# Multiplying the pooled mixer quarters as float32, with a place of their own for the own tokens

## The edit

- Mixer quarters with j < 2 are no longer split. TensorE multiplies the raw float32 quarter with `y_f`, one float32 tile that takes the place of `yh` and `yl`. Four splits of 92 go, and the four VectorE instructions for `yl`.
- `w_hi` is one tile of eight quarters. Its eighth quarter lies where `own_f` is, and panel PM's last quarter takes place 0 instead (free after pool quarter 0). `own_f` is computed on VectorE before the compressed keys' low parts, no longer after the softmax of group 0. `inv_count` has a place of its own.
- `pooling_product` comes after the first float32 merge quarter; ScalarE makes `y_f` after all four window exponentials.
- The remaining four mixer splits are spread anew: w_lo at turns 6 and 12 of group 0, at 3 and 8 of group 1.
- In the first key product (PKA), the matmuls with x_hi come ahead of those with x_lo within each step k. VectorE makes both remaining w_lo of panel PQ before `keys_lo(1)`.

```diff
-SPLIT = [q for q in ORDER if not whole(q[0])]
+SPLIT = [(n, j) for n, j in ORDER if not whole(n) and not (n in (PAB, PAB + 1) and j < 2)]
...
-        w_hi = [at(f"w_hi{s}", [P, 4, 2 * HALF], U[6 + s], F32R) for s in range(2)]
+        w_hi = at("w_hi", [P, 8, 2 * HALF], U[6], F32R)
+        def hi_at(n, j):
+            if n <= PU:
+                return j
+            if n == PM:
+                return (4, 5, 6, 0)[j]
+            return (4 + j) if (n - PAB) % 2 else (1, 2, 3, 0)[j]
...
@@ ScalarE
             for r in range(GR):
                 win_exponentials(r)
-                if r == 2:
-                    act.wait_ge(y_mm, 1)
-                    gates_tanh(0)
-                    for g in range(4):
-                        nc.scalar.activation(yh[:, g], ps[:, 4, g * P:(g + 1) * P], ACT.Copy, ...
+            act.wait_ge(pooled_done, 1)
+            gates_tanh(0)
+            act.wait_ge(y_mm, 1)
+            for g in range(4):
+                nc.scalar.activation(y_f[:, g], ps[:, 4, g * P:(g + 1) * P], ACT.Copy, ...
...
-            split_mine(mixers[2:4])
+            split_mine(mixers[2:3])
...
-                if i in (3, 5, 7, 9):
-                    split_mine(mixers[(i + 5) // 2:(i + 7) // 2])
+                if i == 6:
+                    split_mine(mixers[3:])
@@ VectorE
-            los(panel(PQ)[2:3])
+            los(panel(PQ)[2:])
             keys_lo(1)
-            los(panel(PQ)[3:])
...
             values_lo(3)
+            dve.wait_ge(own_hi_done, 1)
+            dve.wait_ge(own_lo_done, 1)
+            dve.tensor_tensor(own_f[:], own[:, :, 0, HALO:].bitcast(F32), own[:, :, 1, HALO:].bitcast(F32),
+                              ALU.add).then_inc(own_f_done, 1)
...
-            wait_quarter_free(dve, PM, 3)
-            dve.tensor_tensor(own_f[:], ...).then_inc(own_f_done, 1)
-            for g in range(4):
-                dve.wait_ge(y_hi_done, 4)
-                dve.scalar_tensor_tensor(yl[:, g], ...).then_inc(y_lo_done, 1)
...
-                if 6 <= i < 12:
-                    los(mixers[i - 4:i - 3])
+                if i in (3, 8):
+                    q = 2 + (3, 8).index(i)
+                    los(mixers[q:q + 1])
@@ TensorE
+                parts = [(i, slice(i * P, (i + 1) * P)) for i in range(2)]
+                for c in range(2):
+                    pe.wait_ge(x_hi_done, c + 1 if k == 0 else k + 2)
+                    for i, w in parts:
+                        nc.tensor.matmul(ps[:, 2 * i + c], <w_hi>, x_hi[:, k, src], ...)
+                        nc.tensor.matmul(ps[:, 2 * i + c], <w_lo>, x_hi[:, k, src], ...)
                 for c in range(2):
                     pe.wait_ge(x_lo_done, c + 1 if k == 0 else k + 2)
-                    for i in range(2):
-                        last = three(ps[:, 2 * i + c], <w_hi>, <w_lo>, x_hi[:, k, src], x_lo[:, k, src], ...)
+                    for i, w in parts:
+                        last = nc.tensor.matmul(ps[:, 2 * i + c], <w_hi>, x_lo[:, k, src], ...)
...
-                    if (g, r) == (0, 3):
-                        pooling_product()
                 merge_quarter(2 * g + 1, 0)
+                if g == 0:
+                    pooling_product()
...
-                wait_quarter(n, j)
+                if j < 2:
+                    wait_raw(pe, n, j)
+                else:
+                    wait_quarter(n, j)
                 for s in range(2):
                     k = 2 * (j % 2) + s
-                    a_hi, a_lo = (yh, yl) if j < 2 else (oTh, oTl)
-                    last = three(ps[:, 2 * (j // 2) + h], a_hi[:, k], a_lo[:, k], ...)
+                    if j < 2:
+                        last = nc.tensor.matmul(ps[:, h], y_f[:, k], pan(raw_of(n), n, j, s), start=k == 0, stop=k == 3,
+                                                skip_group_check=True)
+                    else:
+                        last = three(ps[:, 2 + h], oTh[:, k], oTl[:, k], ...)
```

More of the change, by code:

```diff
@@ L172, in build_program @@
         w_lo = [at(f"w_lo{s}", [P, 4, 2 * HALF], SLOTS[s], F32R) for s in range(5)]
-        w_hi = [at(f"w_hi{s}", [P, 4, 2 * HALF], U[6 + s], F32R) for s in range(2)]
+        w_hi = at("w_hi", [P, 8, 2 * HALF], U[6], F32R)
         EARLY = {PKA: ka, PKB: kb, PV: wv}
         def hi_of(n):
-            return EARLY[n][2] if n in EARLY else w_hi[1 if n == PM else 0 if n <= PU else (n - PAB) % 2]
+            return EARLY[n][2] if n in EARLY else w_hi
+        def hi_at(n, j):
[4 more added lines that the diff above has]
+            return (4 + j) if (n - PAB) % 2 else (1, 2, 3, 0)[j]
         def lo_of(n):
@@ L203, in build_program @@
         ql, QL_AT = place("ql", [P, HEADS, P], F32R)
-        yh, YH_AT = place("yh", [P, 4, P], F32R)
-        yl, YL_AT = place("yl", [P, 4, P], F32R)
+        y_f, YH_AT = place("y_f", [P, 4, P])
+        inv_count, _ = place("inv_count_sb", [P, 4, P])
         halo_ok, _ = place("halo_ok_sb", [P, 4, HALO])
@@ L228, in build_program @@
         v_far = at("v_far", [P, FAR_TOKENS], YH_AT)
-        inv_count = at("inv_count_sb", [P, 4, P], YL_AT)
         w_pool = at("w_pool_sb", [P, 4, P], ATT_AT)
@@ L296, in build_program @@
         u_scaled, pool_step, pooled_done = sem("u_scaled"), sem("pool_step"), sem("pooled_done")
-        y_mm, y_hi_done, y_lo_done = sem("y_mm"), sem("y_hi_done"), sem("y_lo_done")
+        y_mm, y_done_f = sem("y_mm"), sem("y_done_f")
         chid_mm, gelu_step, gelu_arg, gelu_tanh, chid_done = (sem("chid_mm"), sem("gelu_step"), sem("gelu_arg"),
@@ L346, in wait_hi_free @@
             elif n == PM:
-                eng.wait_ge(v_mm, TT - FAR)
+                if j < 3:
+                    eng.wait_ge(v_mm, TT - FAR)
+                else:
+                    wait_quarter_free(eng, PU, 0)
             elif n == PAB:
-                wait_quarter_free(eng, PU, j)
+                if j < 3:
+                    wait_quarter_free(eng, PU, j + 1)
+                else:
+                    wait_quarter_free(eng, PM, 3)
             elif n == PAB + 1:
@@ L358, in split_hi @@
             wait_hi_free(eng, n, j)
-            op(hi_of(n)[:, j], raw_of(n)[:, j]).then_inc(hi_done, 1)
+            op(hi_of(n)[:, hi_at(n, j)], raw_of(n)[:, j]).then_inc(hi_done, 1)
         def split_lo(eng, n, j):
             eng.wait_ge(hi_done, split_count(n, j))
-            eng.tensor_tensor(lo_of(n)[:, j], raw_of(n)[:, j], hi_of(n)[:, j].bitcast(F32),
+            eng.tensor_tensor(lo_of(n)[:, j], raw_of(n)[:, j], hi_of(n)[:, hi_at(n, j)].bitcast(F32),
                               ALU.subtract).then_inc(lo_done, 1)
@@ L667, in _ @@
                 win_exponentials(r)
-                if r == 2:
-                    act.wait_ge(y_mm, 1)
-                    gates_tanh(0)
-                    for g in range(4):
-                        nc.scalar.activation(yh[:, g], ps[:, 4, g * P:(g + 1) * P], ACT.Copy,
-                                             scale=cols[:, C_PSC + g:C_PSC + g + 1]).then_inc(y_hi_done, 1)
-            mixers = ORDER[ORDER.index((PAB, 0)):ORDER.index((PO, 0))]
+            act.wait_ge(pooled_done, 1)
+            gates_tanh(0)
+            act.wait_ge(y_mm, 1)
+            for g in range(4):
+                nc.scalar.activation(y_f[:, g], ps[:, 4, g * P:(g + 1) * P], ACT.Copy,
+                                     scale=cols[:, C_PSC + g:C_PSC + g + 1]).then_inc(y_done_f, 1)
+            mixers = SPLIT[SPLIT.index((PAB, 2)):SPLIT.index((PO, 0))]
             for i in range(NB):
@@ L1007, in _ @@
                     win_masked(r + 1)
-            dve.wait_ge(own_hi_done, 1)
-            dve.wait_ge(own_lo_done, 1)
-            wait_quarter_free(dve, PM, 3)
-            dve.tensor_tensor(own_f[:], own[:, :, 0, HALO:].bitcast(F32), own[:, :, 1, HALO:].bitcast(F32),
-                              ALU.add).then_inc(own_f_done, 1)
-            for g in range(4):
-                dve.wait_ge(y_hi_done, 4)
-                dve.scalar_tensor_tensor(yl[:, g], ps[:, 4, g * P:(g + 1) * P], cols[:, C_PSC + g:C_PSC + g + 1],
-                                         yh[:, g].bitcast(F32), ALU.mult, ALU.subtract).then_inc(y_lo_done, 1)
-            mixers = ORDER[ORDER.index((PAB, 0)):ORDER.index((PO, 0))]
+            mixers = SPLIT[SPLIT.index((PAB, 2)):SPLIT.index((PO, 0))]
             for i in range(NB):
@@ L1190, in _ @@
                     wait_quarter(PKA, j)
+                parts = [(i, slice(i * P, (i + 1) * P)) for i in range(2)]
+                for c in range(2):
+                    src = slice(c * HALF, (c + 1) * HALF)
+                    pe.wait_ge(x_hi_done, c + 1 if k == 0 else k + 2)
+                    for i, w in parts:
+                        nc.tensor.matmul(ps[:, 2 * i + c], pan(hi_of(PKA), PKA, hi_at(PKA, j), s, w, KCOLS), x_hi[:, k, src], start=k == 0,
+                                         stop=False, skip_group_check=True)
```

(43 more changed lines are left out.)

## The program it belongs to

```python
h = rmsnorm(x, g1);  proj = h @ w_in          # q, k/v of 3 branches, branch gates, u_pool, merge
a = nsa_attention(q, k..., v..., gates) @ w_attn_proj      # compressed, selected and window branches
p = trailing means of u_pool over 2, 4, 8, 16 tokens, minus u_pool
b = ((p @ w_pool per group) * pool_scale) @ w_pool_proj    # w_pool_proj: 512 x 1024
x = x + (sigmoid(merge0) * a + sigmoid(merge1) * b) @ w_out
h = rmsnorm(x, g2);  x = x + relu(h @ w_ff1)**2 @ w_ff2
return rmsnorm(x, g_final)
```

## Baseline

| | |
|---|---|
| time, median of 3 runs | 313.56 us (313.32 to 326.22) |
| profiled execution: its time, and span of its slowest core | 311.32 us, 309.5 us |
| TensorE (PE) busy | 286.4 us, 93% |
| VectorE (DVE) busy | 236.4 us, 76% |
| ScalarE (ACT) busy | 188.7 us, 61% |
| splits: w_hi on ACT, w_lo on DVE | x92, 1056 ns and 1222 ns each |
| float32 merge matmuls, L1380 | x48 records (two for one matmul), 24.2 us busy |
| chain that ended last | PE 64%, DVE 22%, DMA 4%, ACT 4% |
| mean granted TensorE clock, core 5 | 0.975 |

### Its profile

The page is one execution under the profiler, slowest core; times in us unless marked ns, Lnnn a source line. Parts: engine busy times, 40 slices in busy tenths (PEclk is TensorE's granted clock), DMA queues, the critical chain, the costliest instruction groups (busy, mean ns, idle before and its releaser), DMA issues.

```text
span 309.5 us, 3922 instructions; the slowest of 8 cores (305.1 to 309.5 us)
## 1 busy us (share of the span) xinstructions
PE 286.4 (93%) x1397; PEld 226.9 (73%) x1397; DVE 236.4 (76%) x365; ACT 188.7 (61%) x290; POOL 14.9 (5%) x16
## 2 busy tenths in 40 slices
PE   8799999989999967997999689999999999999992
PEld 8577887979999844675556457776788888888871
DVE  0589944987548894788757956888899889889883
ACT  2879621545457444469556554874879668768833
POOL 0000800000000270000000000000000000000000
PEclk9999979999999995999999979999999999999998
DMA  5999950068208999700394008999999999999201
GB/s 119 303 262 287 319 218 2 1 217 257 105 2 210 319 279 374 312 0 1 71 364 178 0 2 251 318 284 352 331 307 330 330 340 324 330 326 347 109 0 68
DMA packets 19826, 66.17 MB, mean 214 GB/s; under 512 B 2592, under 2 KB 2784, under 8 KB 19680
## 3 DMA queue, kind: packets, MB, share of 16 engines
q1 hardware_dynamic: 19808, 65.93, 66.1%
HBM read 65.40 MB, written 0.52 MB: 213 GB/s over the span
## 4 chain that ended last, share of the span: by engine, by line
PE 64%; DVE 22%; DMA 4%; ACT 4%; issue 2%; SPq 2%; ACTq 0%; DVEq 0%
PE ps L1150 15%; PE ps L1152 14%; PE ps L1151 14%; PE ps L1380 7%; DVE w_lo L364 7%; DMA w_ka_raw<-w_k 4%; DVE ptl L938 3%; DVE cmp_in L810 3%; DVE prob L863 2%; PE ps L1411 2%; SPq L436 1%; PE ps L1241 1%; PE ps L1252 1%; DVE prob L854 1%; PE ps L1171 1%
## 5 line engine op out<-in xcount | busy, mean ns | idle before, releaser
L364 DVE TENSOR_TENSOR w_lo<-w_raw,w_hi 128x1024 fp32r<-128x1024 f32 x92 | 108.1, 1222 | 0.4 <-ACT w_hi L529 0.3
L529 ACT ACTIVATE w_hi<-w_raw 128x1024 fp32r<-128x1024 f32 x92 | 92.4, 1056 | 9.6 <-PE ps L1152 6.4
L938 DVE TENSOR_TENSOR ptl<-ps,pth 128x512 fp32r<-128x512 f32 (+1 forms) x28 | 19.0, 685 | 12.7 <-ACT pth L529 12.7
L529 ACT ACTIVATE pth<-ps 128x512 fp32r<-128x512 f32 (+1 forms) x28 | 16.6, 597 | 19.3 <-PE ps L1411 18.9
L1150 PE MATMUL ps<-w_hi,x1Th 128*128 128x512 f32 x64 | 26.2, 409 | 0.7 <-DVE w_lo L364 0.7
L626 ACT ACTIVATE prob<-prob,shift 128x1024 f32<-128x1024 f32 (+2 forms) x24 | 18.5, 775 | 13.5 <-DVE shift L879 7.3
L1380 PE MATMUL ps<-w_raw,own_f 128*128 128x512 f32 x48 | 24.2, 635 | 2.4 <-issue 2.4
L1150 PE MATMUL ps<-w_hi,hTh 128*128 128x512 f32 x64 | 25.5, 399 | 0.3 <-DVE hTl L1108 0.3
L1152 PE MATMUL ps<-w_hi,x1Tl 128*128 128x512 f32 x64 | 25.4, 396 | 0.0
L1151 PE MATMUL ps<-w_lo,x1Th 128*128 128x512 f32 x64 | 25.3, 395 | 0.0
L1152 PE MATMUL ps<-w_hi,hTl 128*128 128x512 f32 x64 | 25.2, 393 | 0.0
(11 more groups left out here) (216 smaller groups left out, 616.5 us busy)
## 6 DMA issues: line engine op xcount, KB each, us to landing
w_raw<-w_panels SPq DMA_DIRECT2D x104, 512.0 KB, 15.7
x_raw<-x_t SPq DMA_DIRECT2D x7, 512.0 KB, 11.8
w_v_raw<-w_v SPq DMA_DIRECT2D x4, 280.0 KB, 13.2
w_ka_raw<-w_k SPq DMA_DIRECT2D x4, 256.0 KB, 11.1
w_kb_raw<-w_k SPq DMA_DIRECT2D x4, 256.0 KB, 17.9
w<-w SPq DMA_DIRECT2D x1, 1024.0 KB, 11.1
mask_sb<-mask SPq DMA_DIRECT2D x1, 608.0 KB, 14.7
x_raw<-x_t SPq DMA_DIRECT2D x2, 256.0 KB, 7.5
```

The costliest lines, as they stand in the source:

```text
L364: eng.tensor_tensor(lo_of(n)[:, j], raw_of(n)[:, j], hi_of(n)[:, j].bitcast(F32), ALU.subtract).then_inc(lo_done, 1)
L529: return nc.scalar.activation(dst, src, ACT.Copy)
L938: dve.tensor_tensor(ptl_parts[B % TURN_BUFS][0:n], turn_bank(B)[0:n], pth[0:n, B % TURN_BUFS].bitcast(F32), ALU.subtract).then_inc(pt_lo, 1)
```

## Forecast, written ahead of the run

TensorE was taken to set the end, paused or paced by VectorE in four places: 1.9 + 1.2 + 3.4 + 4.1 - 1.6 = 9.0 us, taken as 8.2 us for possible early loss. Predicted 305.3 us, range 301 to 310 us.

## Timing with the edit

The edit saved 3.3% of the run time.

| | before | after |
|---|---|---|
| time, median of 10 runs | 313.60 us | 302.84 us |
| ratio after / before, 95% interval | | 0.9669 [0.9643, 0.9695] |
| span of a core, mean over executions and cores (+- 1.96 standard errors) | 308.2 +- 0.3 us (108 cores) | 298.5 +- 0.3 us (86 cores) |
| profiled execution: spans of its eight cores | 305.1 to 309.5 us | 296.9 to 302.2 us |

The change makes the kernel 10.8 us faster, 3.3%. In some executions cores ran at a lower granted clock through the whole feed-forward part, so the core spans and stage times, here and for the experiments, take only cores whose mean granted clock was 0.93 or more, but for the stages of the kernel with four idle subtractions, which take all eight cores. The spans of the kernel before come from the executions that ran beside the experiments.

A forecast was written before the change was run, and what follows sets the result against it.

The forecast's parts named there:

- TensorE waited for own_f; moving it is worth 3.4 us.: Before the first transposes: own_f computed long before removes 2.38 us idle and a half-clock quarter (3.75 instead of 1.72 us); 3.4 us.
- Four weight subtractions leave turns that VectorE paced: 4.1 us.: Second group's turns: four 1.13 us subtractions leave VectorE; five turns gain 0.83 us each, 4.1 us.
- The last split of the query panel moves ahead: 1.2 us.: Last query panel split, now ahead of two key corrections: TensorE was waiting for it, worth about its own 1.2 us.
- In the first key product x_hi comes first: 1.9 us.: First key product: each step begins with x_hi halves, ready at 22.3 us against a 24.8 us start; about 1.9 us gained.
- A pooled quarter in float32 costs more: 1.6 us against.: Four pooled quarters: 1.72 us each against 1.4 us, 1.3 us lost, plus 0.3 us if the first meets a low clock.
- Some of the early gain may be lost in VectorE's compression stage: VectorE's compression stage: some early gain may be lost, so the 9.0 us sum is taken as 8.2 us.
- From the first float32 merge quarter to the end, whatever it gains stays gained.: First float32 merge quarter to the end: TensorE's gains are kept, as feed-forward transfers wait for TensorE and shift with it.
- The feared case, half clock through all four pooled quarters: Pooled quarters at 3.5 us each, adding about 7 us, while early gains vanish in VectorE's queue: about 316 us.

## Review

### Why the prediction was right in its direction, and where its terms were off

The prediction said 305.3 us, from 301 to 310 us; the time was 302.84 us, a gain of 10.8 us where 8.3 us was forecast.

**Main cause.** TensorE used to stand, at one point, for `own_f`, a VectorE addition of 1.2 us that was done only after the softmax of the first group, and it came back from that wait at half clock: 2.38 us idle, then 3.75 us for a merge quarter that takes 1.72 us otherwise. In the changed kernel the addition is long done by then, and TensorE runs at full granted clock from the query product to its last matmuls on all eight cores of the profiled execution. With the late addition put back alone, TensorE stood 4.87 us, the quarter took 3.75 us at a granted clock of 0.50, and a core took 5.9 us longer.

The reverse gave less: the early addition alone, in the kernel before, made a core only 1.9 +- 1.4 us shorter and the slowest core no shorter at all (313.88 us, against 312.66 us beside it). There TensorE lost its clock at the pooling product on seven of eight cores (1.63 to 2.05 us for 1.13 us), and on three of them twice more. So the early addition is needed for the gain, and it does not bring it alone.

The second cause is VectorE's load in the second group's turns: with four idle subtractions added to the changed kernel, the stage from the first transposes to the mixer quarters took 58.6 us instead of 56.0 us, and with the pooled quarters split again 59.9 us and a core 3.3 us more.

The Trainium skill says in "TensorE: Matmul & The Clock Gate", section "What's actually happening", that the gate has a half and a full rate and follows how busy TensorE has lately been. By that the trace agrees: after 4.87 us of idle time the granted clock was 0.50, and with TensorE busy for 18.8 of 20 us it was 1.00. Elsewhere busy time as the profile counts it does not tell: on a core of the changed kernel TensorE's records leave no gap from 32 to 42 us, and yet the clock fell to 0.50 at 35.8 us, in a run of 32 matmuls of one column each.

Point by point:

- *TensorE waited for own_f; moving it is worth 3.4 us.* Right for the changed kernel. From the first selected scores to the first transposes it took 27.9 us before and 23.3 us after, 4.6 us less; the addition now sits in VectorE's chain ahead of those scores and costs 1.1 us there. 3.5 us remain. With the pooling product's old place put back the stage took 23.9 us, so that place did not bring the 4.6 us. But the early addition alone brought only 25.0 us: 23.6 us on one core that kept its clock, 25.0 to 25.3 us on the other seven. The term holds only where the shorter waits that are left (0.76 and 1.36 us there) do not cost the clock as well, and the prediction said nothing of that.
- *Four weight subtractions leave turns that VectorE paced: 4.1 us.* Right in size: the stage from the first transposes to the mixer quarters went from 60.2 to 56.0 us, 4.3 us on unrounded times. The reason is right for 2.6 us, which four idle subtractions brought back. The rest goes with what else the split had: ScalarE's four roundings, and one remaining subtraction that stood in a late turn and now stands in turn 3. Which of them was not isolated.
- *The last split of the query panel moves ahead: 1.2 us.* Right: from the query product to the compression product it took 6.7 us before and 5.6 us after. It was 6.7 us in both profiled kernels without this move and 5.6 us in all six with it.
- *In the first key product x_hi comes first: 1.9 us.* The second key product did begin 1.8 us earlier (34.6 to 32.8 us). The step that failed is that this would arrive: the query product began only 0.4 us earlier in the two profiled executions. With the old order put back alone, the query product began at 59.0 us instead of 57.9 us and a core took 1.3 +- 0.9 us more, so some 1.1 us is kept on average. Between the two products lies a stretch that took 23.3, 24.9 or 26.5 us from core to core in one and the same execution, with a mean of 24.1 us before and 25.5 us after. Its length follows TensorE's granted clock: 1.00 throughout where it took 23.3 us, 0.50 from 36 to 40 us where it took 26.5 us. The prediction had no term for this.
- *A pooled quarter in float32 costs more: 1.6 us against.* This term was mis-sized by about 1 us. The four quarters took 6.6 us on every core after, and 6.4 us in the mean before; the attention quarters behind them took 0.4 us more (6.7 to 7.1 us). The step that failed: I set 1.72 us of float32 against 1.4 us of split work, both at full clock. But TensorE, which VectorE held back in the turns before, came to the split quarters with a low clock on four of the eight cores, which needed 7.2 us instead of 5.7 us. After the change the turns keep TensorE busy and no core paid it. I added 0.3 us for a low clock where I should have taken off what it had already cost.
- *"Some of the early gain may be lost in VectorE's compression stage": 0.8 us against.* The early gain was lost, 1.4 us of it, between the second key product and the query product, but at TensorE and not at VectorE: on the core that took 26.5 us, ScalarE's step that opens VectorE's compression inputs began at 47.75 us, and at 45.68 us on the one that took 23.3 us. From the compression product on, the only growth is own_f's own 1.1 us, counted above.
- *"From the first float32 merge quarter to the end, whatever it gains stays gained."* Nearly: from the first down product to the last matmul it took 81.9 us before and 82.1 us after in the mean, but 83.4 us on the slowest core of the profiled execution after, where ScalarE waited for weights.

Summed over the stages, the change is 8.5 us in the mean of the cores of the two profiled executions. Over all executions it is 9.6 us a core, and 10.8 us in the time: the profiled execution before was itself a quick one, 311.3 us against a median of 313.6 us, and the one after a slow one, 303.95 us against 302.84 us. That the forecast of 8.2 us came so near to 8.5 us is in part luck: of the early gain 1.5 us did not arrive, and the float32 quarters priced 1.1 us too high and the 0.8 us taken off make good for it. A sum made from a single execution's rows carries this.

The feared case, half clock through all four pooled quarters, did not come: the 16 records of the four quarters took 7.08 us on a core at full clock, where four at the 3.75 us measured at half clock would take 15 us, by estimate.

The Trainium skill, in "TensorE: Matmul & The Clock Gate", section "HAM oscillation — how this bites in real kernels", describes a TensorE that waits between bursts and starts each at the low rate. The late addition put back alone shows it: 4.87 us of idle time, then 3.75 us for a quarter that takes 1.72 us.

### What to carry to other kernels

When an engine waits for a small piece of another engine's work, count the low-clock stretch behind the wait too, in both kernels: here a 1.2 us addition in the wrong place cost a core 5.9 us. Then look for the next place that can cost the clock: the same addition moved alone, in the kernel before, gained a core only 1.9 +- 1.4 us. Look for operands that depend on nothing recent and compute them where their engine has slack, but expect to pay their own duration if that place is itself on the chain (1.1 us here). A dearer matmul (1.72 us against 1.4 us a quarter) can pay when it takes preparation off an engine that paces TensorE; what it is worth is read in the stage where the preparation ran, not where the matmul runs.

### What the runs showed that I had not expected

- In the kernel after, the weight stream comes near to setting the end. ScalarE's first step of the splits sat idle 10.0 us for DMA on the slowest core, and DMA rose from 4% to 16% of the chain that ended last. On that core the part from the first down product on took 83.4 us, and 81.7 us on the five quickest cores. The next gain upstream may be lost there; that was not tried.

```profile
ACT w_hi L542 <- DMA w_raw<-w_panels: 8.4, 13, 1.6
```

  (waits of the slowest core after, from 185 us on: total us, times, longest; on core 5 before it was 3.0 us in 7 times.)
- The clock can fall while the profile shows TensorE busy without a gap: on seven of eight cores after, and four of eight before, it was low for a part of the second key product. In each case it fell during the 32 one-column matmuls of the norm's column sums or within 1.5 us of their end. Whether another form of these sums would keep it was not tried.
- Clock losses come in equal portions. The stretch from the second key product to the query product took 23.3, 24.9 or 26.5 us, and the split pooled quarters 5.7 or 7.2 us, on cores that run the same program in the same execution. A part worth 1 us can be hidden by one such portion, and only the mean over many cores shows it.
